# Moving GpSimd's last eight hidden-state sums behind the level chain, and three low parts of the scores to VectorE

## The chip, the cores and the metric

The kernel runs on all 8 cores of one Trainium2 chip. Each core computes the output of its own 32 latent tokens; the cores exchange nothing. The metric is the device time in microseconds (us) of the slowest core.

## What is computed

One layer of a hybrid backbone with 256 latent and 256 context tokens of width 2048, in float32. Two token mixers read one input projection. Mixer A (16 heads of 128) is a gated linear scan in both directions; mixer B (4 heads of 256) is a second one in another token order. Both are merged by gates, projected and added to the input:

```python
def hybrid_mixer(h, w_in, ...):
    (a_q, a_i, a_ff, a_fb, a_g, b_q, b_k, b_v, b_rf, b_rb, b_g, m_a, m_b) = jnp.split(h @ w_in, split_at, -1)
    o_a, ... = bidirectional_scan(a_q, 1 - f_f, 1 - f_b, a_i, log(f_f), log(f_b), ...)
    o_b, ... = bidirectional_scan(order(b_q) * B_DK ** -0.5, kb, kb, order(b_v), ...)
    o_a = group_rms_gate(o_a, A_HEADS, a_norm_g, a_g)
    y = sigmoid(m_a) * (o_a @ w_pa) + sigmoid(m_b) * (unorder(o_b) @ w_pb)
    return y @ w_out
```

## The kernel before

The work is written out by hand, one program for each engine, tied together by semaphores. All weights come in 256 loads of 1 MB, in one fixed order (`STREAM`), issued by SyncE (SP) at L554 into 18 slots of SBUF. `places()` fixes which slot each load takes and which event frees that slot; SP waits for these events in the order of the list, so a load whose slot is not yet free holds up all loads behind it.

Activations are kept as two parts, `h_hi` (rounded) and `h_lo` (the rest), so that the long key steps (L846, L848, L849) can multiply at a fast format without losing bits. In the last third of the program the parts are no longer needed and their memory is used again:

- GpSimd (POOL) adds the two parts back into `h_sum_a`, 16 sums of 128x512 (L617), written over `h_hi`. Every four sums free one quarter of `h_lo`, which is a load slot (`("L", 3)`, `("L", 7)`, `("L", 11)`, `("L", 15)` in `places()`; sum number j raises `tail_sum` to j + 1). Here sums 0 to 7 run during the last key step, then POOL makes three low parts (L520, by `low_of`), then sums 8 to 15.
- The level chain: for the last four heads of mixer A, VectorE (DVE) works through six levels. `level_a(1, i + 1)` makes the operands of the next level (L1559 query side, L1562 or L1565 key side, then `grow_a` at L1531 and L1535), TensorE (PE) multiplies them (L830), and `level_a_in(1, i)` copies the result into the scores under a mask (L1579, L1581). It ends with the semaphore `sc_ready`.
- The scores `sc_a` (4 tiles of 128x512) are then split like the activations: ScalarE (ACT) rounds them into `sc_hi` (L1218, the fourth at L1223, after `sc_ready`), and `low_of` subtracts: `sc_lo = sc_a - sc_hi`. Three low parts are POOL's, the fourth is DVE's, after the chain; it raises `sc_done`.
- The ai stage: for each of 16 rows kt of tiles, PE turns `h_sum_a[kt]` (L709, `hidden_turned`), ACT and DVE split the turned tile (L1208, and L1706 in `low_in`), PE multiplies it with `sc_hi` and `sc_lo` (L694, L695, L699, `weighted_parts`), DVE copies the sum out (L1714) and PE multiplies it with a weight load (L651). PE starts the first two rows while the chain still runs (three of four tiles), and waits for `sc_done` and for all low parts before the rest.
- Then two stages of 16 weight loads each, `pa` and `out` (L674), with small reductions between, and the output.

In the main part of the chain's loop the order on DVE was:

```python
for i in range(A_LEVELS + 1):
    if i < A_LEVELS:
        level_a(1, i + 1)
    if i == LOW_LEVEL:
        low_in(1)
    level_a_in(1, i)
dve.drain().then_inc(sc_ready, 1)
```

Of the kernel before, what the change touches and what calls it, by code (L numbers as in the profile page):

```python
# [32 lines left out]
TILES = SLOTS // P  # L33
# [45 lines left out]
K_STEPS = B_TILES + 2 * A_HEADS  # L79
# [55 lines left out]
def places():  # L135


    def m_units(name):
        return [("M", FIRST_UNIT[name] + i) for i in range(KT)]
    freed = [(slot, None) for slot in range(RING)] + USED_UP  # L140


    low = [(RING + i, ("L", 4 * i + 3)) for i in range(LATE_RING // 2)]
    scores = [(SPARE_SLOT + i, ("S", i == SPARE - 1)) for i in range(2, SPARE)]
    left = [(None, ("M", i)) for i in REST_UNITS[:LEFT]]
    freed += low[1:2] + left + low[2:3] + scores + low[3:]

    for turn in range(KT + 2):
        if turn < KT and turn % 4 == 3:
            freed.append((RING + LATE_RING // 2 + turn // 4, ("T", turn)))  # L150
        if turn >= 2:
            freed.append((None, m_units("ai")[turn - 2]))
    freed += [(None, what) for what in m_units("pa") + m_units("out")]
    found, fills = [], [0] * (SPARE_SLOT + SPARE)
    for n in range(len(STREAM)):
        slot, what = freed[n]
        if slot is None:
            assert AT[what] < n
            slot = found[AT[what]][0]
        found.append((slot, fills[slot], what))  # L160
        fills[slot] += 1
    return found


PLACES = places()


# [103 lines left out]
def strided(ap, offset, dims):  # L271
    return bass.AP(tensor=ap.tensor, offset=ap.offset + offset, ap=[list(ap.ap[0])] + [list(d) for d in dims])
# [14 lines left out]
def build_program():  # L287
# [27 lines left out]
    with ExitStack() as stack:  # L315
# [3 lines left out]
        def sem(name):  # L319
            return stack.enter_context(nc.semaphore(name))  # L320
# [131 lines left out]
        c_here, sc_ready, sc_hi_done, sc_done = sem("c_here"), sem("sc_ready"), sem("sc_hi_done"), sem("sc_done")  # L452
# [9 lines left out]
        hi_done, lo_done, half_used = sem("hi_done"), sem("lo_done"), sem("half_used")  # L462
# [4 lines left out]
        tail_sum, sc_low_done = sem("tail_sum"), sem("sc_low_done")  # L467
# [24 lines left out]
        def bank_filled(eng, key):  # L492
            bank, before = USE[key]
            eng.wait_ge(bank_done[bank], before + 1)
            return ps[bank]

        def after_read(eng, key):
            bank, before = USE[key]
            eng.wait_ge(bank_read[bank], before + 1)
# [4 lines left out]
        def read_of(key):  # L504
            return bank_read[USE[key][0]]
# [12 lines left out]
        def low_of(eng, t):  # L518

            return eng.tensor_tensor(sc_lo[:, t, :], sc_a[:, t, :], sc_hi[t].bitcast(F32), ALU.subtract)  # L520
# [8 lines left out]
        SUM_LEVEL, LOW_LEVEL = 2, 4  # L529
# [33 lines left out]
        @block.gpsimd  # L563
        def _(pool):
            for dst, src in ((ident[:, :], ident_d), (lbl, lb_d), (b_col, b_col_d), (g_col, g_col_d)):
                pool.dma_start(dst, src).then_inc(consts, 16)

            def own_hidden(part):

                at = slice(part * KT // 2, (part + 1) * KT // 2)  # L570
                pool.wait_ge(h32_done, (part + 1) * KT // 2)
                pool.tensor_copy(h_own[:, at, :], xT[:, at, OWN0:SLOTS]).then_inc(own_done, 1)

            own_hidden(0)

            pool.wait_ge(m_used, 2 * KT - RING)
            for dst, src in ((wr_raw, wr_d), (bgk, bgk_d), (sel, sel_d), (mask_a[:, :], mask_a_d),
                             (lm_a[:, :, :], lm_a_d), (perm[:, :, :], perm_d),
                             (row_sel[:, :], row_sel_d)):
                pool.dma_start(dst, src).then_inc(late_consts, 16)  # L580
            pool.dma_start(fold, fold_d).then_inc(fold_here, 16)
            own_hidden(1)

            pool.wait_ge(h_done, KT)
            pool.drain()
            pool.memset(gk_raw, 0.0).then_inc(gk_zero, 1)
            pool.wait_ge(gk_zero, 1)
            for part in range(RPARTS):
                for s in range(2):
                    at = (2 * part + s) * RANK  # L590
                    pool.dma_start(gk_raw[at:at + RANK, s, :], gk_d[s]).then_inc(gk_here, 16)

            for n in range(2 * B_TILES):
                pool.wait_ge(sp_ready, n + 1)
                pool.tensor_tensor(fB[n % 2], fB[n % 2], zab[n % 2], ALU.add).then_inc(lf_ready, 1)  # L595

            bank_filled(pool, ("z", B_TILES - 1, 1))
            pool.dma_start(lm_b, lm_b_d).then_inc(lm_b_here, 16)
            pool.dma_start(row_b, rows_d[B_GATE]).then_inc(bias_here, 16)

            for n, (what, dst) in enumerate(((B_GAIN, row_b), (A_GAIN, row_a), (X_OWN, x_own),
                                             (FINAL, fin_row))):
                if what == A_GAIN:

                    bank_filled(pool, ("ownT",))
                    pool.dma_start(perm_back, perm_back_d).then_inc(perm_back_here, 16)
                if what == FINAL:

                    pool.wait_ge(half_used, 2 * K_STEPS - 1)
                    for kt in range(KT):  # L610
                        if kt == KT // 2:
                            pool.wait_ge(half_used, 2 * K_STEPS)

                            for t in range(TILES - 1):
                                pool.wait_ge(sc_hi_done, t + 1)
                                low_of(pool, t).then_inc(sc_low_done, 1)
                        pool.tensor_tensor(h_sum_a[:, kt, :], h_hi[:, kt, :].bitcast(F32), h_lo[:, kt, :].bitcast(F32),  # L617
                                           ALU.add).then_inc(tail_sum, 1)
                pool.wait_ge(row_used, n + 1)
                pool.dma_start(dst, rows_d[what]).then_inc(rows_here[n], 16)  # L620
# [614 lines left out]
        def _(dve):  # L1235
# [89 lines left out]
            low = slice(2 * RANK, 4 * RANK)  # L1325
# [245 lines left out]
            def level_a_in(batch, i):  # L1571
                first, end = BATCHES[batch]
                at = slice(first * OWN, end * OWN)
                dve.drain()
                bank = bank_filled(dve, ("alev", batch, i))
                dst, src = sc_a[OWN_P:P, TILES - 1, at], bank[OWN_P:P, at]
                if i == 0:
                    after_read(dve, ("scT", end - 1))
                    dve.tensor_copy(dst, src).then_inc(read_of(("alev", batch, i)), 1)  # L1579
                else:  # L1580
                    dve.copy_predicated(dst.rearrange("p (h n) -> p h n", n=OWN),  # L1581
                                        strided(lm_a[OWN_P:P, i - 1, :], 0, [[0, end - first], [1, OWN]]),
                                        src.rearrange("p (h n) -> p h n", n=OWN)
                                        ).then_inc(read_of(("alev", batch, i)), 1)
# [70 lines left out]
            for k in range(K_STEPS + 1):  # L1655
# [5 lines left out]
                for step in before:  # L1661
                    kind, i = step[0], (step[1] if len(step) > 1 else None)
# [38 lines left out]
            def low_in(kt):  # L1701
                bank = bank_filled(dve, ("gaT", kt))
                dve.wait_ge(turned_hi, kt + 1)
                if kt >= 2:
                    bank_filled(dve, ("gaM", kt - 2))
                dve.tensor_tensor(w_lo[kt % 2][:, 0:SLOTS], bank[:, :], w_hi[kt % 2][:, 0:SLOTS].bitcast(F32),  # L1706
                                  ALU.subtract).then_inc(read_of(("gaT", kt)), 1)
# [11 lines left out]
            for i in range(A_LEVELS + 1):  # L1719
                if i < A_LEVELS:  # L1720
                    level_a(1, i + 1)
                if i == LOW_LEVEL:
                    low_in(1)
                level_a_in(1, i)
            dve.drain().then_inc(sc_ready, 1)
            dve.wait_ge(sc_hi_done, TILES)
# [143 lines left out]
```

## Time and profile before

| | us |
|---|---|
| median of 3 runs | 906.75 (906.15 to 918.28) |
| span of the profiled execution, slowest core (core 7) | 906.2 |
| spans of the 8 cores | 898.1 to 906.2 |
| PE busy | 804.0 (89%) |
| DVE busy | 415.0 (46%) |
| ACT busy | 258.3 (29%) |
| POOL busy | 61.1 (7%) |
| bytes moved by DMA | 277.56 MB, mean 306 GB/s |

The span runs from the first to the last instruction of core 7; all times in rows are counted from its start. The busy shares are averages over stages with different limits, so the rows below are taken from the stretch around the change, 750 us to the end, and from the queues that feed it. In a timeline a row gives start, duration, engine, line, operation, output<-input, and in brackets the idle time of the engine before it and what ended that. A row with "x8" merges eight instructions; its duration is that of all.

### The profile page before, as it was taken

The page shows a single profiled execution, that of the slowest core. Times are in us where ns is not written, and L with a number is a line of the kernel's source. Part 1 is how long each engine was busy: PE and PEld are TensorE (multiplying, and loading weights), DVE is VectorE, ACT ScalarE, POOL GpSimd, SP SyncE. Part 2 cuts the span into 40 slices and gives each one's busy share as a digit, 9 for nine tenths or more (in the row PEclk, how much of TensorE's full clock was granted, in tenths as well). Part 3 has the DMA queues.
Part 4 walks back from the last instruction along what each step waited for, and adds up shares of the span by engine and source line. Part 5 has one row for each costly group of instructions (what it writes and reads, how often), then busy time and mean ns, then how long its engine had stood idle before and what let it go on. Part 6 is the DMA issues. An engine that isn't in the chain of part 4 may idle for free.

```text
span 906.2 us, 15232 instructions; the slowest of 8 cores (898.1 to 906.2 us)
## 1 busy us (share of the span) xinstructions
PE 804.0 (89%) x5493; PEld 527.2 (58%) x5493; DVE 415.0 (46%) x926; ACT 258.3 (29%) x415; POOL 61.1 (7%) x67
## 2 busy tenths in 40 slices
PE   1476899998989989999999999999999993999774
PEld 0032556565647657777777777777777762777220
DVE  1205115226755669888544463443565638333000
ACT  2226116217765621221213223122322211111100
POOL 1000010102210200000000000000000046000000
PEclk9996999999999999999999999999999996899875
DMA  8999999999899999989898676999999898899995
GB/s 271 341 342 346 324 337 314 302 325 319 270 337 333 310 316 316 294 301 308 302 318 295 222 252 223 304 318 342 308 341 327 284 338 282 265 342 336 305 324 217
DMA packets 39209, 277.56 MB, mean 306 GB/s; under 512 B 4752, under 2 KB 5088, under 8 KB 5856
## 3 DMA queue, kind: packets, MB, share of 16 engines
q1 hardware_dynamic: 37152, 268.71, 88.2%
q10 hardware_dynamic: 720, 4.21, 1.4%
q0 software_dynamic: 1264, 3.66, 1.4%
q8 instruction: 46, 0.75, 0.4%
q14 instruction: 27, 0.22, 0.1%
HBM read 276.30 MB, written 0.26 MB: 305 GB/s over the span
## 4 chain that ended last, share of the span: by engine, by line
PE 65%; DMA 23%; DVE 4%; ACT 3%; DVEq 2%; issue 2%; ACTq 1%; SPq 0%; POOL 0%; POOLq 0%
DMA raw<-weights 20%; PE bank L846 13%; PE bank L674 13%; PE bank L849 12%; PE bank L848 12%; DMA a_state<-weights 4%; PE bank L709 2%; PE bank L651 2%; PE bank L694 2%; PE bank L699 2%; PE bank L695 2%; PE bank L718 2%; ACT w_hi L982 1%; PE bank L659 1%; PE bank L820 1%
## 5 line engine op out<-in xcount | busy, mean ns | idle before, releaser
L846 PE MATMUL bank<-h_hi,w_hi 128*128 128x512 f32 (+1 forms) x640 | 245.8, 384 | 2.4 <-DVE w_lo L1240 2.4
L848 PE MATMUL bank<-h_lo,w_hi 128*128 128x512 f32 (+1 forms) x640 | 237.1, 370 | 0.0
L849 PE MATMUL bank<-h_hi,w_lo 128*128 128x512 f32 (+1 forms) x640 | 237.0, 370 | 0.0
L1240 DVE TENSOR_TENSOR w_lo<-raw,w_hi 128x1024 fp32r<-128x1024 f32 x76 | 92.3, 1224 | 199.2 <-ACT w_hi L982 198.8
L982 ACT ACTIVATE w_hi<-raw 128x1024 fp32r<-128x1024 f32 x76 | 79.9, 1057 | 305.6 <-DMA raw<-weights 208.0
L846 PEld LDWEIGHTS bank<-h_hi,w_hi 128*128 128x128 f32 x640 | 121.7, 190 | 55.3 <-issue 41.3
L849 PEld LDWEIGHTS bank<-h_hi,w_lo 128*128 128x128 f32 x640 | 121.0, 189 | 16.2
L848 PEld LDWEIGHTS bank<-h_lo,w_hi 128*128 128x128 f32 x640 | 121.4, 190 | 13.9
L674 PE MATMUL bank<-raw,small 128*32 128x512 f32 x256 | 45.1, 791 | 48.4 <-DMA raw<-weights 37.7
L674 PE MATMUL bank<-raw,h_own 128*32 128x512 f32 x616 | 77.3, 605 | 5.6 <-DMA raw<-weights 5.6
L674 PEld LDWEIGHTS bank<-raw,small 128*32 128x32 f32 x256 | 6.6, 121 | 74.4 <-issue 74.4
L674 PEld LDWEIGHTS bank<-raw,h_own 128*32 128x32 f32 x616 | 15.1, 108 | 39.6 <-issue 39.6
L674 PE MATMUL bank<-raw,e_state 128*32 128x512 f32 x168 | 25.6, 705 | 4.5 <-DMA raw<-weights 2.7
L595 POOL TENSOR_TENSOR a_state<-a_state,b_state 128x512 f32<-128x512 f32 x16 | 20.2, 1285 | 130.9 <-ACT b_state L1111 130.9
L617 POOL TENSOR_TENSOR h_sum_a<-h_hi,h_lo 128x512 f32<-128x512 f32 x16 | 20.2, 1293 | 82.4 <-PE bank L849 82.4
L1208 ACT ACTIVATE w_hi<-bank 128x512 fp32r<-128x512 f32 x16 | 9.6, 599 | 56.4 <-PE bank L709 56.4
L620 POOL DMA_DIRECT2D e_state<-rows x4 | 2.2, 542 | 345.0 <-DVEq L1623 197.8
L1076 ACT ACTIVATE a_state<-bank 128x384 f32<-128x384 f32 (+1 forms) x32 | 17.5, 546 | 17.3 <-PE bank L849 12.1
L1706 DVE TENSOR_TENSOR w_lo<-bank,w_hi 128x512 fp32r<-128x512 f32 x16 | 11.1, 692 | 22.4 <-ACT w_hi L1208 22.2
L1524 DVE TENSOR_TENSOR a_state<-a_state 128x352 f32<-128x352 f32 (+1 forms) x32 | 18.9, 592 | 2.8 <-issue 0.4
L674 PE MATMUL bank<-raw_late,e_state 128*32 128x512 f32 x104 | 17.2, 753 | 2.7 <-DMA raw_late<-weights 2.7
L699 PE MATMUL bank<-sc_lo,w_hi 128*128 128x512 f32 x64 | 18.2, 408 | 0.0
(266 smaller groups left out, 933.0 us busy)
## 6 DMA issues: line engine op xcount, KB each, us to landing
raw<-weights SPq DMA_DIRECT2D x211, 1024.0 KB, 10.4
b_state<-weights SPq DMA_DIRECT2D x21, 1024.0 KB, 10.8
raw_late<-weights SPq DMA_DIRECT2D x18, 1024.0 KB, 12.1
a_state<-weights SPq DMA_DIRECT2D x6, 1024.0 KB, 10.5
xs<-tokens ACTq DMA_DIRECT2D x4, 1024.0 KB, 23.3
e_state<-rows POOLq DMA_DIRECT2D x5, 256.0 KB, 8.9
e_state<-level_masks_b POOLq DMA_DIRECT2D x1, 448.0 KB, 9.4
perm_s<-perm POOLq DMA_DIRECT2D x1, 384.0 KB, 10.0
```

Source lines behind the costliest of these rows:

```text
L595: pool.tensor_tensor(fB[n % 2], fB[n % 2], zab[n % 2], ALU.add).then_inc(lf_ready, 1)
L617: pool.tensor_tensor(h_sum_a[:, kt, :], h_hi[:, kt, :].bitcast(F32), h_lo[:, kt, :].bitcast(F32), ALU.add).then_inc(tail_sum, 1)
L651: mm = pe.matmul(bank[j * OWN:(j + 1) * OWN, i * P:(i + 1) * P], g_a[kt % SUMS][:, head * OWN:(head + 1) * OWN], w[:, head * P:(head + 1) ...
L674: mm = pe.matmul(bank[j * OWN:(j + 1) * OWN, :], lhs, w[:, j * CH:(j + 1) * CH], start=kt == 0, stop=kt == KT - 1)
L694: pe.matmul(bank[:, :], hi, sc_hi[t], start=t == 0, stop=False)
L699: mm = pe.matmul(bank[:, :], hi, sc_lo[:, t, :], start=False, stop=t == TILES - 1)
L846: pe.matmul(dst, hi, h_hi[:, kt, first_slot:SLOTS], start=n < 2 * B_TILES and i == 0 or kt == 0, stop=False)
L848: pe.matmul(dst, hi, h_lo[:, kt, first_slot:SLOTS], start=False, stop=False)
L849: mm = pe.matmul(dst, lo, h_hi[:, kt, first_slot:SLOTS], start=False, stop=n < 2 * B_TILES and i == KT // 2 - 1 or kt == KT - 1)
L982: act.activation(w_hi[half][:, :], w[:, half * (UNIT // 2):(half + 1) * (UNIT // 2)], ACT.Copy).then_inc(hi_done, 1)
L1240: dve.tensor_tensor(w_lo[half][:, :], raw[slot][:, half * (UNIT // 2):(half + 1) * (UNIT // 2)], w_hi[half][:, :].bitcast(F32), ALU.subtra ...
L1524: dve.tensor_tensor(e[:, 0:o0], e[:, 0:o0], k[:, 0:o0], ALU.mult).then_inc(kk_read, 1)
```

## The change

POOL's second eight sums no longer start when the last key step is over and the low parts are made, but when `sc_ready` is raised. The three low parts go to DVE, one each in the rounds i = 2, 3 and 4 of the chain's loop (`SUM_LEVEL` is 2), behind `level_a` (and `low_in(1)` in round 4) and ahead of `level_a_in`. The list of freed slots follows: the slot freed by sum 11 now comes behind the three slots that the scores free.

```diff
     left = [(None, ("M", i)) for i in REST_UNITS[:LEFT]]
-    freed += low[1:2] + left + low[2:3] + scores + low[3:]
+    freed += low[1:2] + left + scores + low[2:]
...
                     for kt in range(KT):
                         if kt == KT // 2:
-                            pool.wait_ge(half_used, 2 * K_STEPS)
-
-                            for t in range(TILES - 1):
-                                pool.wait_ge(sc_hi_done, t + 1)
-                                low_of(pool, t).then_inc(sc_low_done, 1)
+
+                            pool.wait_ge(sc_ready, 1)
                         pool.tensor_tensor(h_sum_a[:, kt, :], h_hi[:, kt, :].bitcast(F32), h_lo[:, kt, :].bitcast(F32),
                                            ALU.add).then_inc(tail_sum, 1)
...
                 if i == LOW_LEVEL:
                     low_in(1)
+                if i >= SUM_LEVEL and i - SUM_LEVEL < TILES - 1:
+                    dve.wait_ge(sc_hi_done, i - SUM_LEVEL + 1)
+                    low_of(dve, i - SUM_LEVEL).then_inc(sc_low_done, 1)
                 level_a_in(1, i)
```

On DVE, from the end of round 3's `level_a` to the last low part, the kernel before has these rows (L1535 ends `grow_a`, L1581 is `level_a_in`, L1706 is `low_in(1)`, L520 is the fourth low part):

```order
L1535 TENSOR_TENSOR a_state<-a_state 128x2x8x8
L1581 COPY_PREDICATED a_state<-lm_a,bank1 32x128
L1559 TENSOR_TENSOR b_state<-small,a_state 128x2x4x16
L1565 TENSOR_TENSOR b_state<-a_state,b_state 128x2x4x16
L1706 TENSOR_TENSOR w_lo1<-bank4,w_hi1 128x512
L1581 COPY_PREDICATED a_state<-lm_a,bank0 32x128
L1581 COPY_PREDICATED a_state<-lm_a,bank1 32x128
L520 TENSOR_TENSOR sc_lo<-a_state,w_lo1 128x512
```

The changed kernel has these (its lines behind the POOL program are numbered 3 lower, so L1532 is L1535, and so on):

```order
L1532 TENSOR_TENSOR a_state<-a_state 128x2x8x8
L520 TENSOR_TENSOR sc_lo<-a_state,w_hi1 128x512
L1578 COPY_PREDICATED a_state<-lm_a,bank1 32x128
L1556 TENSOR_TENSOR b_state<-small,a_state 128x2x4x16
L1562 TENSOR_TENSOR b_state<-a_state,b_state 128x2x4x16
L1703 TENSOR_TENSOR w_lo1<-bank4,w_hi1 128x512
L520 TENSOR_TENSOR sc_lo<-a_state,w_lo0 128x512
L1578 COPY_PREDICATED a_state<-lm_a,bank0 32x128
L1578 COPY_PREDICATED a_state<-lm_a,bank1 32x128
L520 TENSOR_TENSOR sc_lo<-a_state,w_lo1 128x512
```

Two of the three new L520 stand here, each ahead of a masked copy; the first one stands one round earlier in the same position.

On SP, the queue of weight loads before, from the loads that the last two units of `pb` free (`m_used`) to the first that the ai stage frees (raw_late2 waits for sum 11, raw_late3 for sum 15):

```order
L554 DMA raw1<-weights 128x2048 [waits m_used]
L554 DMA raw3<-weights 128x2048 [waits m_used]
L554 DMA raw_late2<-weights 128x2048 [waits tail_sum]
L554 DMA a_state<-weights 128x2048 [waits sc_ready]
L554 DMA b_state<-weights 128x2048 [waits sc_ready]
L554 DMA a_state<-weights 128x2048 [waits sc_done,sc_low_done]
L554 DMA raw_late3<-weights 128x2048 [waits tail_sum]
L554 DMA raw2<-weights 128x2048 [waits m_used]
```

and in the changed kernel:

```order
L554 DMA raw1<-weights 128x2048 [waits m_used]
L554 DMA raw3<-weights 128x2048 [waits m_used]
L554 DMA a_state<-weights 128x2048 [waits sc_ready]
L554 DMA b_state<-weights 128x2048 [waits sc_ready]
L554 DMA a_state<-weights 128x2048 [waits sc_done,sc_low_done]
L554 DMA raw_late2<-weights 128x2048 [waits tail_sum]
L554 DMA raw_late3<-weights 128x2048 [waits tail_sum]
L554 DMA raw2<-weights 128x2048 [waits m_used]
```

The load into raw_late2 has moved behind the three loads of the scores; the rest of the queue keeps its order, with other slots for some loads.

## Rows read from the trace of the kernel before

**Rows 1.** The page, part 4: the chain that ended last, by engine.

```profile
PE 65%; DMA 23%; DVE 4%; ACT 3%; DVEq 2%; issue 2%; ACTq 1%; SPq 0%; POOL 0%; POOLq 0%
```

**Rows 2.** The chain of waits in order of time, last 70 us: start us, us, what.

```profile
847.99 13.69 PE bank L674 x104
...
864.09 33.15 DMA a_state<-weights
```

**Rows 3.** Windows: stretch, length, each engine's busy time, PEclk, DMA share, GB/s.

```profile
762.00:768.00 6.00, 0.61 (x8) 0.51 (x8) 5.41 (x7) 0.00 (x0) 6.00 (x6) 0.54 0.82 302
768.00:774.00 6.00, 3.76 (x15) 2.73 (x16) 4.01 (x9) 0.63 (x1) 0.38 (x1) 0.50 0.01 4
774.00:776.00 2.00, 2.00 (x6) 1.52 (x6) 0.00 (x0) 0.00 (x0) 0.00 (x0) 0.50 0.93 332
776.00:840.00 64.00, 64.00 (x712) 49.23 (x710) 20.64 (x30) 8.40 (x14) 0.00 (x0) 1.00 0.99 334
...
850.00:852.00 2.00, 2.00 (x16) 0.50 (x12) 0.00 (x0) 0.00 (x0) 0.00 (x0) 0.70 0.20 61
852.00:896.00 44.00, 33.85 (x232) 8.35 (x224) 1.39 (x2) 0.60 (x1) 0.00 (x0) 0.74 1.00 332
```

**Rows 4.** Timeline of DVE, 751 to 774 us: start, us, instruction [idle before].

```profile
751.93 0.29 DVE L1559 TENSOR_TENSOR b_state<-small,a_state 128x128 f32<-128x128 f32 x1 [0.16 <-issue]
...
752.82 0.29 DVE L1535 TENSOR_TENSOR a_state<-a_state 128x128 f32<-128x128 f32 x1
...
754.21 0.29 DVE L1559 TENSOR_TENSOR b_state<-small,a_state 128x128 f32<-128x128 f32 x1 [0.16 <-issue]
754.42 1.37 DVE L1565 TENSOR_TENSOR b_state<-a_state,b_state 128x128 f32<-128x128 f32 x1
...
758.56 0.31 DVE L1581 COPY_PREDICATED a_state<-lm_a,bank 32x128 f32<-32x128 uint32 x1 [0.19 <-issue]
...
769.18 0.29 DVE L1559 TENSOR_TENSOR b_state<-small,a_state 128x128 f32<-128x128 f32 x1 [0.16 <-issue]
769.39 0.28 DVE L1565 TENSOR_TENSOR b_state<-a_state,b_state 128x128 f32<-128x128 f32 x1
769.90 0.69 DVE L1706 TENSOR_TENSOR w_lo<-bank,w_hi 128x512 fp32r<-128x512 f32 x1 [0.23 <-issue]
...
771.22 0.31 DVE L1581 COPY_PREDICATED a_state<-lm_a,bank 32x128 f32<-32x128 uint32 x1 [0.16 <-issue]
772.40 0.69 DVE L520 TENSOR_TENSOR sc_lo<-a_state,w_lo 128x512 fp32r<-128x512 f32 x1 [0.87 <-ACT w_lo L1223]
```

**Rows 5.** Timeline of POOL, 754 to 769 us.

```profile
754.23 2.69 POOL L520 TENSOR_TENSOR sc_lo<-a_state,w_hi 128x512 fp32r<-128x512 f32 x2 [6.88 <-ACT w_hi L1218]
...
758.18 10.19 POOL L617 TENSOR_TENSOR h_sum_a<-h_hi,h_lo 128x512 f32<-128x512 f32 x8
```

**Rows 6.** Timeline of PE, 755 to 775 us.

```profile
755.36 0.35 PE L830 MATMUL bank<-b_state 128*32 128x32 f32 x3
...
758.26 0.60 PE L709 MATMUL bank<-ident_s,h_sum_a 128*128 128x128 f32 x4
...
770.85 0.77 PE L694 MATMUL bank<-w_hi 128*128 128x512 f32 x1 [0.31 <-DVE w_lo L1706]
...
773.64 0.76 PE L694 MATMUL bank<-w_lo,w_hi 128*128 128x512 f32 x1
```

**Rows 7.** Timeline of SP, the weight loads' queue.

```profile
755.36 1.63 SPq L554 DMA_DIRECT2D raw<-weights  x2
763.37 0.33 SPq L554 DMA_DIRECT2D raw_late<-weights  x1
771.65 0.33 SPq L554 DMA_DIRECT2D a_state<-weights  x1
...
850.02 2.02 SPq L554 DMA_DIRECT2D raw<-weights  x2
```

## Prediction, made before the change was run

> **What bounds the kernel now.** Read first the end of the chain that ended last, which is mostly PE and then DMA [rows 1]. In order of time its last pieces are the pa stage, which starts at 847.99, and then one DMA entry of 33.15 us: the last weight load is issued at 864.09 and lies in the queue until 897.2 [rows 2]. So the out stage runs at the pace of the loads, and these were freed, one after another, by the units of pa. Second, read the windows for whether the DMA engines had work before that [rows 3]. They did not in two places: 768 to 774 has a share of 0.01, and 850 to 852 has 0.20, until the loads issued from 850.02 on [rows 7] arrive. The second hole says that just ahead of the out stage the loads waited for PE, not PE for the loads: whatever starts the ai stage earlier moves pa, the issues from 850.02 on, and the end. Between 776 and 840 PE is busy without a break [rows 3], so that stage has a fixed length and only its start counts.
>
> Third, read what its start waits for. PE begins the first two rows of tiles at 770.85 and the rest at 773.64 [rows 6]; the releasers are DVE's `low_in(1)` (L1706, 769.90) and the fourth low part (L520, 772.40), which follows the end of the level chain, the SP issue on `sc_ready` at 771.65 [rows 4, 7]. The chain is DVE's, and it is slow: from 754.21 to 769.18 it needs 14.97 us for three rounds [rows 4]. In that time POOL runs without a pause, three low parts from 754.23 and eight sums from 758.18 to 768.37 [rows 5]. L1565 takes 1.37 us at 754.42 and 0.28 us at 769.39, when POOL has finished, with the same shape [rows 4]. That points at POOL as the cause.
>
> **The chain without POOL.** The clean round is in the rows: from the start of L1559 at 751.93 to the end of L1535 at 753.11 is 1.18 us, 0.19 us of idle before the masked copy, 0.31 us for it and 0.16 us idle after it [rows 4], together 1.84 us. Three rounds are 5.52 us in place of 14.97. One wait takes the place of some of that: the first of the three masked copies needs PE's level product, which ends at 755.71 [rows 6], where DVE alone would be there at 755.58; with the 0.17 us that such a wait takes to be seen (the same as the idle 0.16 to 0.19 of these rows) the round loses 0.3 us. The next level products stand behind PE's turned tile, which ends at 758.86 [rows 6], before DVE needs them.
>
> **What DVE takes over.** Three low parts of 0.69 us each, the duration of DVE's own L520 [rows 4], plus the 0.16 us of the drain behind it. Two lie in these rounds: 1.70 us. The third lies between L1706 and the last two copies and costs 0.69 us. They wait for nothing: POOL could start its copies of the same work at 754.23 [rows 5], so all that they read was ready by 757.
>
> So round 4 starts at 754.21 + 5.52 + 0.30 + 1.70 = 761.73, where it was 769.18. L1706 comes 7.45 us earlier, at 762.45, and PE's first rows of tiles with it. From L1559 at 769.18 to the issue on `sc_ready` at 771.65 are 2.47 us [rows 4, 7]; with the third low part `sc_ready` comes at 764.9, which is 6.8 us earlier.
>
> **What the sums meet in their new place.** POOL makes 8 sums of 10.19 us / 8 = 1.27 us [rows 5], from about 765.0 to 775.2. The fourth low part on DVE would start at 765.65 (0.75 us after `sc_ready`, as before) and now lies beside the first of them. What blocks is told by two kinds of rows: L1565, which reads two tensors of SBUF, waits for POOL's instruction to end, but L1581 at 758.56, with one input in PSUM, takes 0.31 us beside POOL and 0.31 us at 771.22 without it [rows 4]. So I price the fourth low part at the rest of one sum: until 766.3, then 0.69 us, done at 767.0 (bounds: 766.3 if it isn't held up, 768.3 if it is for a whole sum more). DVE's other work there, L1706 and L1714, has one input in PSUM, and I count it at nothing; 1.1 us each, the difference of the L1565 rows, is the price if that is wrong. The Trainium skill ("SBUF — State Buffer", section "Who interferes with whom") says that VectorE's second SBUF read goes through GpSimd's port, and that whoever starts first holds it for the whole instruction; an instruction with one SBUF input doesn't contend. That speaks against putting the sums beside the fourth low part, and by that rule the sum is mine; the trace agrees, 1.37 against 0.28 us and 0.31 against 0.31 us. Without it the low part would be done at 766.3 and PE 0.65 us sooner.
>
> PE is released 0.26 us after DVE's end (769.90 + 0.69 to 770.85 [rows 4, 6]): 767.25 in place of 773.64, **6.4 us earlier**. Its own first rows of tiles, begun at 763.4, are done by 766.2 even if they take the 2.79 us (770.85 to 773.64 [rows 6]) that they had at half clock, so they don't hold it. The sums themselves are in time: sum 8 ends near 766.3, but PE turns tile 8 only after six more rows of about 4.4 us (the 64 us stretch of rows 3 holds nearly fifteen of the sixteen).
>
> **What the loads do.** The load freed by sum 11 was issued at 763.37 [rows 7]; now it waits for the scores and for sum 11, at about 770.2. A load is 1.049 MB, at 332 GB/s [rows 3] 3.16 us, so the queue before it runs dry at 768.0 - 3.16 = 764.85. New loads are issued at 764.9, and take 2.4 us to flow (771.65 to 774 [rows 3, 7]): 2.45 us dry, in place of 6. The load behind sum 15, at 775.2, holds up the first that the ai stage frees, but four loads (12.6 us) are in flight from 764.9 on, so nothing runs dry. Idle time of the DMA engines before was 1.08 + 5.94 + 0.14 + 0.64 + 1.60 = 9.4 us over the first five windows [rows 3]. Of this 2.45 us remain, or 3.5 us with the same thin stretch ahead of them, so the loads can end 5.9 to 7.0 us earlier. This is about what PE gains: I take 6.2 us, between the lower of these and PE's 6.4.
>
> **Sum.** The profiled execution's span 906.2 - 6.2 = 900.0; the median of the runs is 0.55 us above that span: 900.5 us. This is 0.7%; a measurement of this kernel tells about 2% from no change.
>
> **Rivals.**
> 1. The loads decide. If only the first hole of the DMA engines shrinks, and the second can't be used because the loads ahead of it are still under way when PE frees the next ones, the gain is 6 - 2.45 = 3.5 us: 903.2. For it: the moved load leaves 7 us later, and the DMA share is 0.99 in the ai stage. Against it: the hole at 850.
> 2. PE's clock. It was granted 0.50 from 768 to 776, and 1.00 after that [rows 3]. In the change PE starts the real work 6.4 us earlier but with a new wait from 766.2 to 767.25 in it. Before, some 2.4 us of the ai stage were at the low level (773.64 to 776). If the low level lasts a whole row of 4.4 us longer, half of that, 2.2 us, is lost again, and with some of the next, 3: 902.7 to 903.5. If it is at 2.4 GHz from 767 on, 1.2 us more is won on PE, but the loads stop it at 7.0: 899.7.
> 3. The hold moves along: POOL's sums block all of DVE's work, also that with an input in PSUM. On the path are then the copy out and `low_in` of the first rows, 2 to 3 times 1.1 us: 902.7 to 903.8. Against it: the L1581 rows.
> 4. Slower: the long rows aren't POOL's doing but belong to these operands' strides. Then the chain keeps its 14.97 us and the three low parts add 3 x 0.85 = 2.55 us at the start of the ai stage: 909.3. It decides if L1565 still takes over 1 us when POOL is idle. Against it: the same shapes at 751.93 to 753.1 and at 769.39.
>
> **How the numbers follow.** My forecast (899.5 to 902) has 0.68, rival 1 has 0.11, 2 has 0.10, 3 has 0.05, 4 has 0.03; 0.03 is for a gain over 7.2 us. The range takes in rivals 1 to 3 but not 4, and below the bound by the loads plus 0.6 us, the distance of the lower two runs: 898.6 to 904.2. All of these cases are within 2%, so that has 0.98, and each side 0.01.
>
> **What would show it.** Right: in the changed profile L1565 (there L1562) at 0.28 us in the chain; `sc_ready` (SP's issue behind it) some 6.8 us earlier relative to the end of the last key step; POOL's last eight sums behind it; the fourth low part near 1.3 us; the DMA hole of 6 us cut to 2 or 3; the hole ahead of the out stage smaller or gone; the out stage's 33 us entry unchanged. Wrong: long DVE rows with POOL idle, slow L1703 or L1711 beside POOL, or a hole at 850 that stays while the end moves less than the start of the ai stage.

## The result, and the profile after

The changed kernel takes 901.46 us (median of 20 runs) where the kernel before takes 906.13 us (20 runs). The ratio is 0.9942, with a 95% interval of 0.9931 to 0.9952: 5.3 us faster (4.3 to 6.3), against a forecast of 6.2 us. The medians take in some runs in which the cores of one die had a lower granted clock (up to 985.89 us); the ratio is taken over the others. The gain is small, 0.6%, but its interval lies clear of no change. The span of the profiled execution, again that of the slowest core (core 3 this time), is 900.4 us, where it was 906.2 us.

Single times in the two traces can't be subtracted, because the stages ahead of the change end at other times (the first of POOL's sums starts at 739.33 us on core 3 here, at 737.39 on core 7 before). So times below are also given from that first sum on. Lines behind the POOL program are numbered 3 lower than before.

The chain on DVE, timeline of the changed kernel (L1556, L1562, L1578, L1703 answer to L1559, L1565, L1581, L1706 of [rows 4]):

```profile
755.77 0.29 DVE L1556 TENSOR_TENSOR b_state<-small,a_state 128x128 f32<-128x128 f32 x1 [0.16 <-issue]
755.98 0.29 DVE L1562 TENSOR_TENSOR b_state<-a_state,b_state 128x128 f32<-128x128 f32 x1
...
757.37 0.31 DVE L1578 COPY_PREDICATED a_state<-lm_a,bank 32x128 f32<-32x128 uint32 x1 [0.35 <-PE bank L827]
...
759.23 0.69 DVE L520 TENSOR_TENSOR sc_lo<-a_state,w_hi 128x512 fp32r<-128x512 f32 x1
...
763.26 0.29 DVE L1556 TENSOR_TENSOR b_state<-small,a_state 128x128 f32<-128x128 f32 x1 [0.16 <-issue]
...
763.98 0.69 DVE L1703 TENSOR_TENSOR w_lo<-bank,w_hi 128x512 fp32r<-128x512 f32 x1 [0.23 <-issue]
...
765.90 0.31 DVE L1578 COPY_PREDICATED a_state<-lm_a,bank 32x128 f32<-32x128 uint32 x1 [0.16 <-issue]
767.08 1.13 DVE L520 TENSOR_TENSOR sc_lo<-a_state,w_lo 128x512 fp32r<-128x512 f32 x1 [0.87 <-ACT w_lo L1220]
...
770.50 0.69 DVE L1711 COPY a_state<-bank 128x512 f32<-128x512 f32 x1 [1.44 <-PE bank L696]
```

L1562 now takes 0.29 us where it took 1.37, and from the first of these L1556 to the one at 763.26 are 7.49 us where three rounds took 14.97. Two low parts of 0.69 us are in this. The chain ends at 766.21. The last L520, the fourth low part, takes 1.13 us where it took 0.69. L1711 copies out of PSUM and takes 0.69 us beside POOL's sums, as L1714 does before without them (0.69 us at 776.5).

POOL in the changed kernel (answers to [rows 5]):

```profile
739.33 9.96 POOL L614 TENSOR_TENSOR h_sum_a<-h_hi,h_lo 128x512 f32<-128x512 f32 x8 [82.42 <-PE bank L846]
766.39 10.43 POOL L614 TENSOR_TENSOR h_sum_a<-h_hi,h_lo 128x512 f32<-128x512 f32 x8 [17.09 <-DVEq L1725]
```

The last eight sums lie behind the chain, and beside the fourth low part. PE (answers to [rows 6]):

```profile
764.92 0.47 PE L691 MATMUL bank<-w_hi 128*128 128x512 f32 x1 [0.51 <-DVE w_lo L1703]
...
768.76 0.47 PE L691 MATMUL bank<-w_lo,w_hi 128*128 128x512 f32 x1 [2.21 <-DVE sc_lo L520]
```

PE begins its first rows of tiles 25.6 us after the first sum (33.5 before) and the rest 29.4 us after it (36.3 before), in a wait for the low part: the bracket names it. SP and the windows (answers to [rows 7] and [rows 3]):

```profile
756.91 2.46 SPq L554 DMA_DIRECT2D raw<-weights  x2
766.32 0.33 SPq L554 DMA_DIRECT2D a_state<-weights  x1
...
771.91 5.31 SPq L554 DMA_DIRECT2D raw_late<-weights  x2
...
844.00 2.00 SPq L554 DMA_DIRECT2D raw<-weights  x2
```

```profile
762.00:764.00 2.00, 0.37 (x12) 0.29 (x10) 1.45 (x5) 0.44 (x1) 0.00 (x0) 1.00 0.93 369
764.00:766.00 2.00, 1.49 (x13) 1.24 (x14) 1.68 (x4) 0.00 (x0) 0.00 (x0) 1.00 0.43 180
766.00:768.00 2.00, 0.55 (x3) 0.11 (x1) 1.13 (x2) 0.63 (x1) 1.61 (x2) 1.00 0.15 16
768.00:770.00 2.00, 1.24 (x6) 1.05 (x6) 0.90 (x2) 0.00 (x0) 2.00 (x2) 1.00 0.82 283
...
774.00:836.00 62.00, 61.22 (x696) 46.90 (x694) 18.68 (x27) 8.38 (x18) 2.82 (x3) 1.00 1.00 340
844.00:846.00 2.00, 2.00 (x16) 0.53 (x12) 0.00 (x0) 0.00 (x0) 0.00 (x0) 0.65 0.91 305
848.00:890.00 42.00, 28.99 (x212) 7.02 (x208) 1.39 (x2) 0.60 (x1) 0.00 (x0) 0.79 0.98 335
```

The issue on `sc_ready` is at 766.32, the load behind sum 11 has moved to 771.91. The DMA engines' hole is shorter: shares of 0.93, 0.43, 0.15 and 0.82 from 762 to 770, together 3.3 us idle, where 762 to 776 before had 7.2 (6 us of hole and its edges). The second hole, ahead of the out stage, is gone: 844 to 846 has 0.91 where 850 to 852 had 0.20. The end looks as it did (chain of waits, answers to [rows 2]):

```profile
841.96 13.09 PE bank L671 x104
...
858.15 33.40 DMA raw_late<-weights
```

The spans of single cores vary, so the following table takes means over the eight cores of each trace, counted on each core from the start of its first sum. "ai stage" is the start of the first matmul that reads a low part (L699, or L696), "pa frees" is the issue of the first load that a unit of pa frees, "gap" the longest time between two weight loads' landings around the chain. The columns e1 to e6 are the experiments of the next section. How far such means repeat, a second trace of the changed kernel tells (e8 below, on another chip). Its chain's end and its ai stage's start are the same to 0.1 us (27.17 and 30.35); but over cores 4 to 7 of both traces its last load lands 0.8 us later (153.29 against 152.50), and the end comes 0.8 us later. In these two rows smaller differences show nothing.

| us after the first sum | before | changed | e1 | e2 | e3 | e4 | e5 | e6 |
|---|---|---|---|---|---|---|---|---|
| level chain ends | 33.99 | 27.20 | 27.73 | 35.32 | 27.13 | 27.19 | 27.71 | 24.74 |
| fourth low part takes | 0.69 | 1.14 | 1.15 | 0.69 | 1.14 | 0.69 | 0.69 | 1.15 |
| ai stage starts | 36.98 | 30.43 | 31.14 | 38.21 | 30.25 | 29.93 | 30.57 | 27.98 |
| pa frees its first load | 111.94 | 105.56 | 106.43 | 113.76 | 105.17 | 104.97 | 105.54 | 103.21 |
| that load lands | 118.13 | 112.54 | 113.78 | 120.01 | 118.00 | 112.76 | 112.13 | 111.10 |
| last weight load lands | 158.20 | 152.54 | 154.17 | 160.20 | 157.46 | 152.94 | 152.34 | 151.54 |
| end | 167.25 | 161.52 | 163.08 | 169.37 | 166.14 | 161.80 | 161.13 | 160.49 |
| gap | 8.62 | 5.83 | 5.80 | 10.86 | 10.74 | 5.87 | 4.53 | 4.56 |

From before to changed the chain ends 6.79 us earlier, the ai stage starts 6.55 us earlier, pa frees its first load 6.38 us earlier, and of this 5.66 us are left when the last load lands, 5.73 us at the end.

### The profile page after: what moved, and what is told of

It is laid out like the page before. It is cut to its first block, busy times and chain, and to the rows that moved or that the text cites. A ratio compares the mean times of both kernels' runs of the same rounds, so it can differ in the third digit from the quotient of the medians.

```text
span 900.4 us, 15232 instructions; the slowest of 8 cores (892.7 to 900.4 us)
## 1 busy us (share of the span) xinstructions
PE 802.7 (89%) x5493; PEld 526.2 (58%) x5493; DVE 408.0 (45%) x929; ACT 258.5 (29%) x415; POOL 57.3 (6%) x64
## 4 chain that ended last, share of the span: by engine, by line
PE 70%; DMA 20%; DVE 3%; ACT 3%; issue 2%; DVEq 2%; ACTq 1%; SPq 0%; POOL 0%; POOLq 0%
DMA raw<-weights 16%; PE bank L843 14%; PE bank L671 14%; PE bank L845 13%; PE bank L846 13%; DMA raw_late<-weights 4%; PE bank L706 2%; PE bank L648 2%; PE bank L696 2%; PE bank L691 2%; PE bank L715 2%; PE bank L692 1%; PE bank L817 1%; PE bank L656 1%; PE bank L753 1%
## 5 line engine op out<-in xcount | busy, mean ns | idle before, releaser
L1703 DVE TENSOR_TENSOR w_lo<-bank,w_hi 128x512 fp32r<-128x512 f32 x16 | 11.1, 692 | 22.4 <-ACT w_hi L1205 22.1
L671 PE MATMUL bank<-raw_late,e_state 128*32 128x512 f32 x104 | 15.0, 659 | 3.9 <-DMA raw_late<-weights 3.9
L1517 DVE TENSOR_TENSOR_SCAN a_state<-a_state,cols 128x479 f32<-128x479 f32 x16 | 18.1, 1130 | 0.0
```

The source lines that it names most:

```text
L671: mm = pe.matmul(bank[j * OWN:(j + 1) * OWN, :], lhs, w[:, j * CH:(j + 1) * CH], start=kt == 0, stop=kt == KT - 1)
L1517: dve.tensor_tensor_scan(e[:, 1:o0], f[:, 0:o0 - 1], ones(o0 - 1), 1.0, ALU.mult, ALU.mult)
```

## The experiments

The theory: a DVE instruction that reads SBUF twice waits for the POOL instruction in progress when that reads SBUF too; taking POOL out of the chain shortens it, the start of the ai stage moves by as much, and the loads allow about that much. The rivals: the rows are long for another reason; the low parts' move is what helps; the list of slots is what helps; PE alone or the loads alone set the end. Ratios are to the kernel before on the same chip.

**e1: the sums moved without the low parts.** The low parts stay on POOL; the list of slots is the changed kernel's. The edit is against the changed kernel.

```diff
                         if kt == KT // 2:
+                            pool.wait_ge(half_used, 2 * K_STEPS)
+                            for t in range(TILES - 1):
+                                pool.wait_ge(sc_hi_done, t + 1)
+                                low_of(pool, t).then_inc(sc_low_done, 1)
                             pool.wait_ge(sc_ready, 1)
...
-                if i >= SUM_LEVEL and i - SUM_LEVEL < TILES - 1:
-                    dve.wait_ge(sc_hi_done, i - SUM_LEVEL + 1)
-                    low_of(dve, i - SUM_LEVEL).then_inc(sc_low_done, 1)
```

> One part alone: POOL's last eight sums wait for sc_ready, but the three low parts stay on POOL, ahead of that wait; the list of slots is the changed kernel's. Theory (POOL's reads hold DVE's two-input instructions): POOL works beside the chain only for the 4 us of the low parts, so one round of the chain is long (about 5 us) and the next ones 1.84 us; DVE has no low parts to make (minus 2.4 us). sc_ready comes 27 to 28.5 us after the first sum, as in the changed kernel (27.3) and not as before (34.1); time 900 to 902. Rival (the gain is that the low parts left POOL's queue): sc_ready stays at 33 to 34 us, time near 906. Rival (strides make the rows long): sc_ready at 34.

Measured: 903.49 us, ratio 0.9961 (0.9918 to 1.0004); in the table the chain ends at 27.73 us. The timelines of POOL and DVE of this kernel:

```profile
755.35 2.68 POOL L520 TENSOR_TENSOR sc_lo<-a_state,w_hi 128x512 fp32r<-128x512 f32 x2 [6.87 <-ACT w_hi L1218]
757.99 1.34 POOL L520 TENSOR_TENSOR sc_lo<-a_state,w_lo 128x512 fp32r<-128x512 f32 x1
766.47 10.46 POOL L617 TENSOR_TENSOR h_sum_a<-h_hi,h_lo 128x512 f32<-128x512 f32 x8 [7.14 <-DVEq L1725]
```

```profile
755.53 1.37 DVE L1565 TENSOR_TENSOR b_state<-a_state,b_state 128x128 f32<-128x128 f32 x1
...
760.35 0.28 DVE L1565 TENSOR_TENSOR b_state<-a_state,b_state 128x128 f32<-128x128 f32 x1
```

L1565 takes 1.37 us at 755.53, beside POOL's low parts, and 0.28 us at 760.35, when POOL waits. The sums' move alone gives the short chain. Where the low parts are made hardly matters: three on DVE cost it 2.4 us, three on POOL hold one round of DVE up by about as much. The kernel before took 907.53 us on this chip (the same for e2 to e4), 1.4 us more than in the first measurement. Less these 1.4 us, the times of e1 (902.1), e3 (906.3) and e4 (900.7) lie in the ranges expected or 0.1 us off, that of e2 (908.9) 0.9 us above. In the trace the end is 1.56 us behind the changed kernel's, but the interval of the ratio touches 1, so whether the low parts' move is worth a further 1 to 2 us is not settled.

**e2: the low parts moved alone.** The sums follow each other on POOL without a wait for the chain; the list of slots is that of before. The edit is against the kernel before.

```diff
                             pool.wait_ge(half_used, 2 * K_STEPS)
-                            for t in range(TILES - 1):
-                                pool.wait_ge(sc_hi_done, t + 1)
-                                low_of(pool, t).then_inc(sc_low_done, 1)
...
+                if i >= SUM_LEVEL and i - SUM_LEVEL < TILES - 1:
+                    dve.wait_ge(sc_hi_done, i - SUM_LEVEL + 1)
+                    low_of(dve, i - SUM_LEVEL).then_inc(sc_low_done, 1)
```

> The other part alone: DVE makes the three low parts as in the changed kernel, POOL's last eight sums follow its first eight without a wait for the chain; the list of slots is that of the kernel before. Theory: the sums then lie beside the last head's work and the first rounds of the chain (from 10 to 20 us after the first sum), and DVE waits there in place of later: sc_ready at 33 to 36 us, no better than before (34.1); but the loads behind sums 11 and 15 leave early, so the DMA engines have no 6 us hole. Time 903 to 908, as PE sets the start of the ai stage. Rival (moving the low parts is what helps): sc_ready at 28 us, time 901 or less. Rival (the DMA engines' hole decides): time under 902 in spite of a late sc_ready.

Measured: 910.26 us, ratio 1.0004 (0.9971 to 1.0036), and a chain that ends at 35.32 us, later than before. POOL and DVE:

```profile
736.49 21.23 POOL L614 TENSOR_TENSOR h_sum_a<-h_hi,h_lo 128x512 f32<-128x512 f32 x16 [82.42 <-PE bank L846]
```

```profile
749.17 1.23 DVE L1498 COPY a_state<-a_state 128x32 f32<-128x32 f32 x1
...
752.80 2.23 DVE L1517 TENSOR_TENSOR_SCAN a_state<-a_state,cols 128x479 f32<-128x479 f32 x1
...
761.59 0.29 DVE L1562 TENSOR_TENSOR b_state<-a_state,b_state 128x128 f32<-128x128 f32 x1
```

The sixteen sums now run until 757.72, beside the last head's work, and that work is held up in place of the chain: a copy of 32 columns (L1498) takes 1.23 us and the long scan (L1517) 2.23 us, where they take 0.17 and 1.13 us in the changed kernel. From 761.59 on L1562 takes 0.29 us. So the low parts' move gives nothing by itself, and the hold goes where the sums go. One expectation was wrong: the loads' gap didn't shrink but grew to 10.86 us. SP shows why:

```profile
762.53 2.46 SPq L554 DMA_DIRECT2D raw<-weights  x2
765.09 0.38 SPq L554 DMA_DIRECT2D raw_late<-weights  x1
```

The two loads that units of `pb` free, ahead in the list, leave 26.0 us after the first sum where they left after 18.0 us before (755.36): with the last head's work on DVE, PE's last units of `pb` are late too. So the load behind sum 11 leaves at 28.6 us, no earlier than before (26.0), though its sum is long done. The hole now lies ahead of these loads, and e2 doesn't test whether the old hole alone decides.

**e3: the list of slots of before.** All else is as in the changed kernel.

```diff
-    freed += low[1:2] + left + scores + low[2:]
+    freed += low[1:2] + left + low[2:3] + scores + low[3:]
```

> The changed kernel with the list of slots of the kernel before: the load behind sum 11 stands ahead of the three loads of the scores, and so these wait for sum 11, about 5 us after sc_ready. PE's work is not touched. Theory (after the change PE and the loads bound the end together, with under 1 us of slack in the loads): the DMA engines' hole grows by 4.5 to 5.5 us and the end by 3.5 to 5: 904.5 to 906.5. Rival (PE alone sets the end): no change from the changed kernel, 901.

Measured: 907.71 us, ratio 0.9977 (0.9939 to 1.0015). This interval is wide and would allow the whole gain, but on the same chip, over the runs that the ratios take, e3's nine lie at 906.70 to 908.92 and e4's ten at 901.58 to 904.32: most of the gain is lost. SP and two windows of this kernel:

```profile
757.38 2.46 SPq L554 DMA_DIRECT2D raw<-weights  x2
772.36 0.33 SPq L554 DMA_DIRECT2D raw_late<-weights  x1
772.78 0.39 SPq L554 DMA_DIRECT2D a_state<-weights  x1
...
773.80 1.43 SPq L554 DMA_DIRECT2D a_state<-weights  x1
```

```profile
768.00:770.00 2.00, 0.88 (x4) 0.78 (x5) 1.35 (x2) 0.00 (x0) 2.00 (x3) 1.00 0.00 0
770.00:772.00 2.00, 2.00 (x13) 1.66 (x12) 0.69 (x1) 0.60 (x1) 2.00 (x2) 1.00 0.00 0
```

The three loads of the scores wait behind the one for sum 11 until 772.78, though the chain ended before 767, and the DMA engines stand still. In the table PE's column is that of the changed kernel (pa frees at 105.17, 0.4 us earlier), yet the last load lands 4.92 us later, by what the gap grew (4.91 us). So in the changed kernel the loads have little slack, and the new list is a part that the change needs.

**e4: the last eight sums behind the fourth low part.** All else is as in the changed kernel.

```diff
-                            pool.wait_ge(sc_ready, 1)
+                            pool.wait_ge(sc_done, 1)
```

> The changed kernel, but POOL's last eight sums wait for sc_done in place of sc_ready, so that DVE's fourth low part runs without them. Theory (hold by whoever starts first): the fourth low part takes 0.69 us in place of 1.14, PE is released 0.45 us earlier relative to the first sum (30.0 in place of 30.4 us); of the time at most 0.4 us is left, since the loads bound the end too: 900.5 to 901.5. Rival (no hold, the 1.14 us has another cause): it stays at 1.1 us.

Measured: 902.10 us, ratio 0.9921 (0.9885 to 0.9957). DVE and POOL:

```profile
766.66 0.69 DVE L520 TENSOR_TENSOR sc_lo<-a_state,w_lo 128x512 fp32r<-128x512 f32 x1 [0.87 <-ACT w_lo L1220]
```

```profile
767.49 9.96 POOL L614 TENSOR_TENSOR h_sum_a<-h_hi,h_lo 128x512 f32<-128x512 f32 x8 [18.98 <-DVE sc_lo L520]
```

The fourth low part is back at 0.69 us, so the 0.45 us were POOL's hold. The ai stage starts 0.5 us earlier; the last load lands 0.4 us later than in the changed kernel. No gain is seen at the end; but two traces of one kernel differ by 0.8 us there, so e4 doesn't show whether a gain of 0.5 us on PE reaches it.

**e5: POOL writes, but doesn't read.** The kernel before with memsets in place of sums 8 to 15; these sums are left out.

```diff
                     for kt in range(KT):
...
+                        if kt >= KT // 2:
+                            pool.memset(h_sum_a[:, kt, :], 0.0).then_inc(tail_sum, 1)
+                            continue
```

> The kernel before with POOL's last eight sums replaced by eight memsets of the same tiles, so POOL writes as often in the same place but reads nothing there; it leaves out the sums of rows 8 to 15, and the output is not the reference's. Theory (a DVE instruction with two SBUF inputs waits for POOL's reads): beside the memsets L1531, L1535 and L1565 take 0.28 to 0.3 us, beside the three low parts, which read, 1.2 to 1.4 us; the chain ends about 27 to 29 us after the first sum, in place of 34.0. Rival (any POOL work beside DVE slows it, or the strides do): the rows stay at 1.2 us and the chain ends at 32 us or later.

It ran once, on another chip; the chain ends at 27.71 us. POOL and DVE (L1568 is L1565 of before):

```profile
758.04 2.68 POOL L520 TENSOR_TENSOR sc_lo<-a_state,w_hi 128x512 fp32r<-128x512 f32 x2 [6.87 <-ACT w_hi L1221]
760.68 1.33 POOL L520 TENSOR_TENSOR sc_lo<-a_state,w_lo 128x512 fp32r<-128x512 f32 x1
761.96 3.79 POOL L618 MEMSET h_sum_a<- 128x512 f32 x8
```

```profile
758.22 1.37 DVE L1568 TENSOR_TENSOR b_state<-a_state,b_state 128x128 f32<-128x128 f32 x1
...
763.04 0.28 DVE L1568 TENSOR_TENSOR b_state<-a_state,b_state 128x128 f32<-128x128 f32 x1
...
764.94 0.28 DVE L1568 TENSOR_TENSOR b_state<-a_state,b_state 128x128 f32<-128x128 f32 x1
```

At 758.22, beside a low part, L1568 takes 1.37 us; at 763.04 and 764.94, beside memsets, 0.28 us. It is the reading that holds, and not any work of POOL. The memsets take 0.47 us each and are over at 765.75, so only a round and a half lies beside them. If they held DVE up, a row would be longer by up to these 0.47 us; none is.

**e6 and e7: can both bounds, PE and the loads, be moved?** e6 is the changed kernel with the first eight sums moved to DVE, ahead of the last head's work, where DVE waits for the key step:

```diff
-                    pool.wait_ge(half_used, 2 * K_STEPS - 1)
-                    for kt in range(KT):
-                        if kt == KT // 2:
-
-                            pool.wait_ge(sc_ready, 1)
+                    pool.wait_ge(sc_ready, 1)
+                    for kt in range(KT // 2, KT):
...
+                if k == K_STEPS:
+                    dve.wait_ge(half_used, 2 * K_STEPS - 1)
+                    for kt in range(KT // 2):
...
+                        dve.tensor_tensor(h_sum_a[:, kt, :], h_hi[:, kt, :].bitcast(F32),
+                                          h_lo[:, kt, :].bitcast(F32), ALU.add).then_inc(tail_sum, 1)
```

> The changed kernel, and the first eight sums move from POOL to DVE, into the 8.9 us in which DVE waits for the last key step. Theory: DVE makes them in about 5 us (0.62 us each) and is done before the last head's work starts, so L1494 and L1497 there, 1.45 and 1.28 us beside POOL, fall to 0.32 and 0.2 to 0.3 us; the chain ends 25 us after the first sum in place of 27.2, PE and the loads of the scores both move 2.1 us earlier: time about 899, 2 us under the changed kernel. Rival (the loads alone bound the end and aren't moved by this): 901 as the changed kernel. Rival (DVE is late for the last head): 903 or more.

e7 does sums 8 to 11 there too (both range bounds above become `3 * KT // 4`, with a wait on the key step's second half between, and the list is `low[1:3] + left + scores + low[3:]`):

> As the kernel before this one (first eight sums on DVE), and DVE makes sums 8 to 11 too, once the last key step's second half is done; the load behind sum 11 stands again ahead of the scores' loads, and leaves some 25 us earlier than in the changed kernel. Theory (both bounds): the four sums hold the last head's work up by 1.6 to 2.5 us, so PE starts the ai stage about as in the changed kernel (30.0 to 30.9 us after the first sum), and the DMA engines' hole shrinks from 5.8 us between two landings to about 3: the end falls to what PE sets, 900 to 901. Rival (the loads bound the end more than PE): 898.5 or less.

Measured on another chip, on which the kernel before took 911.42 us: e6 904.00 us, ratio 0.9897 (0.9835 to 0.9959); e7 905.97 us, ratio 0.9923 (0.9892 to 0.9954). DVE in e6:

```profile
741.48 4.90 DVE L1658 TENSOR_TENSOR h_sum_a<-h_hi,h_lo 128x512 f32<-128x512 f32 x8 [1.47 <-PE bank L843]
748.92 0.32 DVE L1488 SCALAR_TENSOR_TENSOR a_state<-a_state,cols,mask_a 128x96 f32<-128x96 f32 x1 [2.54 <-ACTq L1071]
```

The eight sums take 4.90 us, and L1488, the first instruction of the last head, 0.32 us; in the changed kernel the same instruction (L1491) takes 1.45 us beside POOL's first sums. The ai stage starts 2.45 us earlier than in the changed kernel, and the last load lands 1.0 us earlier. The changed kernel's trace in the table is of another chip, though; against e8, which is the changed kernel on this chip, the last load lands 1.7 us earlier (151.58 against 153.29, cores 4 to 7), and the gap is shorter as well. e7 shows no gain over e6, and its trace tells why. Over the same cores its ai stage starts at 30.42 us, as in e8 (30.28), so its four sums took back what the first eight had given PE; its gap is 4.14 us where e8 has 5.69, and yet its last load lands no earlier (153.59). Earlier loads alone thus gave nothing.

**e8 to e10: the same chip.** The changed kernel again, e6 again, and e6 with POOL waiting for `sc_done` as in e4.

```diff
-                    pool.wait_ge(sc_ready, 1)
+                    pool.wait_ge(sc_done, 1)
```

> The changed kernel again, as the measure for the two kernels after it on the same chip. The ratio to the kernel before should lie again near 0.994.

> The first eight sums on DVE again, on the same chip as the changed kernel. Theory (the loads now bound the end more than PE): PE starts the ai stage 2.4 us earlier than in the changed kernel, but only about 1 us of it reaches the end: 0.5 to 1.5 us under the changed kernel. Rival (both move together): 2 to 2.5 us under it. Rival: nothing.

> First eight sums on DVE, and POOL's last eight after the fourth low part. PE is released another 0.45 us earlier. Theory (loads bound): the end stays within 0.5 us of the kernel ahead of this one. Rival (PE bounds): 0.5 us under it.

Measured: 0.9949 (0.9933 to 0.9966), 0.9933 (0.9905 to 0.9960) and 0.9934 (0.9915 to 0.9953). The first repeats the result. The second is 1.5 us (0.0016 of 911 us) under it. These two intervals overlap, but both hold the noise of the kernel before; set side by side, the runs that the ratios take have medians of 906.66 us (e8, twelve) and 903.83 us (e9, nine), and seven of e9's nine lie under 904.2, where one of e8's twelve does. In the traces (cores 4 to 7) the ai stage starts 2.2 us earlier in e9 than in e8, the last load lands 1.1 us earlier (152.15) and the end comes 1.2 us earlier. So the first eight sums on DVE are worth something more, 1 to 3 us by these measures; whether only a part of PE's 2.2 us arrives, as expected, or all of it, as the rival had it, isn't settled. The third shows no gain over the second.

## Why the prediction was right, step by step

- **POOL makes the rounds long.** Shown: e1 and e2 move the hold with POOL's work, e5 takes it away by taking the reads away. Rival 4 (strides) is out: the same shapes take 0.28 us whenever POOL doesn't read. How long a round becomes can be read too, from the three instructions behind L1559 in a held round of the kernel before:

```profile
759.57 1.34 DVE L1565 TENSOR_TENSOR b_state<-a_state,b_state 128x128 f32<-128x128 f32 x1
761.01 1.18 DVE L1531 TENSOR_TENSOR b_state<-b_state,a_state 128x128 f32<-128x128 f32 x1
762.26 1.20 DVE L1535 TENSOR_TENSOR a_state<-a_state 128x128 f32<-128x128 f32 x1
```

  They end 1.27 to 1.28 us apart (760.91, 762.19, 763.46), and one of POOL's sums takes 1.27 us: beside the sums the chain gets on by one such instruction per POOL instruction. The next round begins 5.08 us after this one (764.11 after 759.03), four times 1.27, for its four instructions with two inputs in SBUF.
- **The chain, 6.8 us.** Measured 6.79. The term for PE's level product is in it: the round that waits for PE takes 2.07 us (755.77 to 757.84) where the clean one has 1.84, so 0.23 us for the predicted 0.3.
- **The fourth low part, 0.65 us of hold.** Measured 0.45 (1.14 against 0.69), and e4 gives it back. PE's release, predicted 6.4 us earlier, came 6.55 us earlier. That hold was the point where the Trainium skill ("SBUF — State Buffer", section "Who interferes with whom") spoke against the change: it does take place, and e4, which is free of it, shows no gain at the end.
- **Work with an input in PSUM isn't held.** L1711 takes 0.69 us beside POOL and the ai stage has its former length (63.9 against 63.7 us from its first to its last L699 or L696, the mean over cores). Rival 3 is out.
- **PE's clock, rival 2.** On core 3, of the rows above, the clock was granted at 2.4 GHz from 762 on. On three cores of eight (1, 4 and 6) the ai stage took 64.5 to 64.9 us, by the same count, where the others took 63.45. Core 1 of the changed kernel, whose fourth low part ends near 761.3:

```profile
758.00:762.00 4.00, 2.85 (x7) 1.77 (x8) 2.64 (x5) 0.63 (x1) 2.53 (x2) 0.53 0.33 104
762.00:766.00 4.00, 4.00 (x14) 3.17 (x15) 0.85 (x2) 0.45 (x1) 4.00 (x4) 0.62 1.01 422
766.00:770.00 4.00, 4.00 (x48) 3.09 (x47) 1.97 (x3) 0.75 (x2) 3.88 (x4) 1.00 1.05 424
```

  There the clock stood at 0.53 and 0.62 of full speed while the stage began. It costs such a core 1.0 to 1.4 us, less than the 2.2 us that I gave a whole row at 1.2 GHz. The slowest core, from which the result was read, wasn't among them; no row shows why these three were.
- **The loads.** This is the term that was most off. I had 5.9 to 7.0 us and took 6.2; the last load lands 5.66 us earlier. The hole itself came out as the upper estimate (3.3 us idle against 2.45 to 3.5). What was missed is the other end of it: the first load freed by pa lands 6.98 us after its issue (mean over cores) where it took 6.19, because the loads ahead of it are still under way (the DMA share from 844 to 846 is 0.91). In e8's trace it takes 7.29 us. That is the mechanism of rival 1, in part: 0.8 of PE's 6.4 us go there. Neither bound has much room left. e3 delays the loads and not PE, and for a gap 4.9 us longer the last load lands 4.9 us later. e7 makes the gap 1.5 us shorter than in e8, with PE as it was, and the last load lands no earlier. e6 and e9 make both earlier, and 1.7 and 1.1 us of PE's 2.3 and 2.2 arrive. What PE alone would bring isn't shown: e4's 0.5 us are too few to be seen.
- **The range.** Its lower end, 898.6, comes out only from the lowest of the three runs (906.15 - 7.0 - 0.6); from the median, 906.75, it would be 899.1. Nothing hangs on it.

## What to carry to other kernels

Where GpSimd and VectorE work at the same time, read the same instruction's duration beside and away from GpSimd's work: a factor of four or five on the short instructions of a dependent chain made a round of it 5.08 us here in place of 1.90 (e5, 763.04 to 764.94). Moving GpSimd's sums past the chain cost little beside that: 0.45 us of hold in their new place, and a load slot that came free later. Then follow what the moved task released: here the load slots that its sums freed stood in an ordered queue, and without reordering that queue 4.6 of the 5.7 us at the end were lost (e3). After such a change look again for which bound is left: PE and the loads, apart by a hole of 1.6 us before, are now so close that a further gain of some size must move both, as e6 does.

## What was not expected of the hardware

- Copies of 32 columns and scans are held as well: 1.23 us in place of 0.17, and 2.23 us in place of 1.13, beside POOL's sums (e2). Such a copy has only one input, so "two inputs in SBUF" was too narrow; what stayed free beside POOL's reads in the rows of these runs read from PSUM (or, like a memset, nothing). The Trainium skill ("SBUF — State Buffer", section "Who interferes with whom") lists `copy` and `tensor_scalar` as instructions that can take the shared pair too, in their 2-port modes; the rule that one input in SBUF doesn't contend, as the prediction gave it, holds by that section only outside these modes. The trace agrees for this copy, 1.23 against 0.17 us, and for a `tensor_scalar` of 128 columns, 1.28 us beside POOL's first sums (L1494 in the changed kernel) against 0.28 in e6 (L1491); that they ran in such a mode, no run shows.
- The hold is one-sided in its price. POOL's eight sums take 9.96 us where DVE's work beside them has an input in PSUM (e4), 10.43 us beside the fourth low part and 10.19 us beside the chain of the kernel before, while a DVE instruction of 0.28 us beside them takes 1.18 to 1.34 us.
